# Expert rows stored with their gate, and gathers that add into the residual rows

**Trace summary.** How to read it: one execution, slowest core, us unless ns; L and a number is a source line. 1 busy time by engine, 2 the same in 40 slices (tenths; PEclk the granted TensorE clock), 3 DMA queues, 4 the chain that set the end, 5 groups by cost and what they waited for, 6 DMA issues and landing times.

```text
span 1433.1 us, 15187 instructions
## 1 busy us (share of the span) xinstructions
PE 1219.1 (85%) x5220; PEld 880.4 (61%) x5220; DVE 935.7 (65%) x1222; ACT 804.1 (56%) x1062; POOL 82.9 (6%) x150
## 2 busy tenths in 40 slices
PE   1789899999999999753699999999999999997850
PEld 1545464646566564532477877777777877776630
DVE  5296542444444342348388999888888898986638
ACT  1042135253443524420578888888888888875716
POOL 1000000000000000000000000000000000000013
PEclk9998699999999999775799999999999999999975
DMA  8935512121303010512499999999999999979657
GB/s 317 381 124 177 205 59 59 59 73 45 109 8 118 1 45 0 220 55 108 149 365 389 386 387 383 392 387 392 397 385 386 385 385 389 386 292 389 228 193 305
DMA packets 74709, 340.74 MB, mean 238 GB/s; under 512 B 10018, under 2 KB 10546, under 8 KB 47540
## 3 DMA queue, kind: packets, MB, share of 16 engines
q1 hardware_dynamic: 59028, 282.63, 51.5%
q0 software_dynamic: 9456, 35.13, 7.0%
q10 hardware_dynamic: 6192, 22.55, 3.9%
HBM read 300.97 MB, written 39.32 MB: 237 GB/s over the span
## 4 chain that ended last, share of the span: by engine, by line
PE 55%; ACT 18%; DVE 17%; issue 6%; DMA 3%; SPq 1%; ACTq 0%; DVEq 0%; POOL 0%
PE PJ L832 25%; PE PJ L657 9%; PE SC L776 8%; ACT rows_T L1023 7%; ACT expert_weights_high L1015 6%; PE PJ L681 4%; DVE rows_T_low L1479 3%; ACT rows_T_high L1027 2%; DVE expert_weights_low L1216 1%; DMA mixer_tiles<-in_w_ada 1%; PE PJ L694 1%; PE SC L635 1%; PE OB L664 1%; DVE mixer_tiles L1157 1%; DVE gate_rows L1157 1%
## 5 line engine op out<-in xcount | busy, mean ns | idle before, releaser
L1216 DVE TENSOR_TENSOR expert_weights_low<-expert_weights,expert_weights_high 128x2048 fp32r<-128x2048 f32 x210 | 469.0, 2289 | 37.8 <-ACT expert_weights_high L1015 37.8
L1015 ACT ACTIVATE expert_weights_high<-expert_weights 128x2048 fp32r<-128x2048 f32 x210 | 393.4, 1907 | 72.9 <-DVE expert_out L1493 29.4
L832 PE MATMUL PJ<-expert_weights_high,rows_T_high 128*128 128x512 f32 x560 | 223.4, 399 | 40.3 <-DVE rows_T_low L1479 40.3
L657 PE MATMUL PJ<-mixer_weights,mixer_tiles 128*128 128x512 f32 x512 | 234.3, 612 | 0.1
L832 PE MATMUL PJ<-expert_weights_high,rows_T_low 128*128 128x512 f32 x560 | 219.5, 392 | 0.0
L832 PE MATMUL PJ<-expert_weights_low,rows_T_high 128*128 128x512 f32 x560 | 219.0, 391 | 0.0
L657 PEld LDWEIGHTS PJ<-mixer_weights,mixer_tiles 128*128 128x128 f32 x512 | 98.2, 197 | 114.5 <-issue 113.3
L832 PEld LDWEIGHTS PJ<-expert_weights_high,rows_T_high 128*128 128x128 f32 x560 | 105.8, 189 | 68.2 <-issue 34.1
L832 PE MATMUL SC<-expert_weights_high,hidden_T_high 128*128 128x512 f32 x280 | 114.3, 408 | 8.6 <-DVE expert_weights_low L1216 7.0
L832 PEld LDWEIGHTS PJ<-expert_weights_high,rows_T_low 128*128 128x128 f32 x560 | 105.8, 189 | 22.8
L832 PEld LDWEIGHTS PJ<-expert_weights_low,rows_T_high 128*128 128x128 f32 x560 | 106.1, 189 | 21.1
(11 more groups left out here) (253 smaller groups left out, 1388.4 us busy)
## 6 DMA issues: line engine op xcount, KB each, us to landing
expert_weights<-in_w SPq DMA_DIRECT2D x210, 1024.0 KB, 7.7
mixer_weights<-in_w_ada SPq DMA_DIRECT2D x11, 2048.0 KB, 9.1
expert_out_scratch<-expert_out ACTq DMA_DIRECT2D x35, 512.0 KB, 5.9
mixer_tiles<-in_x SPq DMA_DIRECT2D x16, 512.0 KB, 4.1
mixer_weights<-in_w_in SPq DMA_DIRECT2D x4, 2048.0 KB, 17.3
expert_out_scratch<-zeros POOLq DMA_DIRECT2D x4, 2048.0 KB, 10.6
mixer_weights<-in_w_out SPq DMA_DIRECT2D x2, 2048.0 KB, 7.3
x_scratch<-mixer_tiles SPq DMA_DIRECT2D x8, 512.0 KB, 2.6
```

Source lines behind the costliest of these rows:

```text
L657: last = mm(acc[:, :], hTs[:, k, :], win[:, k, c0:c0 + HALF], start=(k == 0), stop=(k == KT - 1))
L832: last = mm(acc[:, :], lhs[:, k, :], rhs[:, k, cols], start=(k == 0 and m == 0), stop=(k == k_tiles - 1 and m == 2))
L1015: f(w_hi[:, n, half], raw[:, n, half], ACT.Copy).then_inc(hi_made[n], 1)
L1216: tt(w_lo[:, n, half], raw[:, n, half], w_hi[:, n, half].bitcast(F32), ALU.subtract).then_inc(lo_made[n], 1)
```

**Timings so far.**

| what | before |
|---|---|
| median of 3 runs | 1433.22 us (1432.31 to 1436.66) |
| the profiled execution: its own time, and the span of its trace | 1435.01 us, 1433.1 us |
| busy over the span: PE, DVE, ACT, GpSimd | 85%, 65%, 56%, 6% |
| loop, 900 to 1100 us: PE, DVE, ACT busy; DMA share | 190.26, 179.79, 169.64 of 200 us; 0.98 |
| extra blocks, 1310 to 1384 us: PE, DVE, ACT busy; DMA share | 61.25, 46.34, 39.71 of 74 us; 0.66 |
| tail, 1384 to 1433 us: PE, DVE, ACT busy; DMA share | 0.20, 31.79, 22.21 of 49 us; 0.74 |
| tail, DVE per tile: second row times gate and add, add residual, scale | 1280, 1224, 1286 ns |
| tail, ACT per tile: scale first row, square, root | 1146, 1054 + 186, 294 ns |
| tail: store of a tile, issue to landing | 3.8 us |
| DVE eviction of 128x512 times `g2` (tensor-tensor) | 681 to 687 ns |
| a DVE scalar-tensor-tensor of 128x512 with a column operand, in the mixer | 0.75 us |

**Task.**

```python
top_v, top_i = lax.top_k(e_sel, TOP_K_INNER)
gate = jax.nn.softmax(top_v, axis=-1) * p_grp[:, None]
expert = grp[:, None] * EXPERTS_PER_GROUP + top_i
...
    return (jax.nn.silu(xb @ w1[e]) * (xb @ w3[e])) @ w2[e]
...
y = y_pad.reshape(total, d)[dest] * wt[order][:, None].astype(h.dtype)
out = jnp.zeros((t, d), h.dtype).at[tok_sorted].add(y.astype(h.dtype))
...
x = x + g2 * hier_moe(h2, ...)
return rms_norm(x, final_gain)
```

**Modification.** A second table is made behind the first, the gate of every slot: 16 more DVE instructions, 16 more float32 matmuls of 48 columns, and a copy. The eviction of an expert block multiplies by the gate of its rows as well as by `g2`. The last gathers no longer fill two buffers per tile: they wait for the residual rows, and add into them in the DMA, first the 8 gathers of the first choices, then the 8 of the second, each behind the landing of the first in its tile. They have a check of their bounds. ACT's scaling and DVE's two additions per tile are gone; the norm reads the residual buffer and writes its result to another.

```diff
+        slot_gate = sb("block_gates", [P, NBLK])
...
-        fy1 = [big[:, (NT + 2 * i) * D:(NT + 2 * i + 1) * D] for i in range(NT)]
-        fy2 = [big[:, (NT + 2 * i + 1) * D:(NT + 2 * i + 2) * D] for i in range(NT)]
+        fo = [big[:, (NT + i) * D:(NT + i + 1) * D] for i in range(NT)]
...
+        block_gate = block_token
...
+            def add_rows(i, j, done):
+                pool.indirect_dma_start(out=fx[:, i, :], out_offset=None, in_=y_dram,
+                                        in_offset=bass.IndirectOffsetOnAxis(ap=sli[:, j, i:i + 1], axis=0),
+                                        bounds_check=NBLK * P - 1, oob_is_err=True, compute_op=ALU.add
+                                        ).then_inc(done[i], 16)
+
             pool.wait_ge(experts_left, 3)
+            pool.wait_ge(fx_in, 16)
             for i in range(NT):
-                for j, dst in enumerate((fy1, fy2)):
-                    pool.indirect_dma_start(out=dst[i], out_offset=None, in_=y_dram,
-                                            in_offset=bass.IndirectOffsetOnAxis(ap=sli[:, j, i:i + 1], axis=0)
-                                            ).then_inc(fy_in[i], 16)
+                add_rows(i, 0, fy1_in)
+            for i in range(NT):
+                pool.wait_ge(fy1_in[i], 16)
+                add_rows(i, 1, fy2_in)
...
             last.then_inc(table_mm, 1)
 
+            pe.wait_ge(gates_made, 1)
+            for m in range(2 * NT):
+                last = mm(OB[:, 0:NBLK], place_hot[:, m, :], block_gate[:, m, :], start=(m == 0),
+                          stop=(m == 2 * NT - 1))
+            last.then_inc(gate_mm, 1)
...
-            def scale_rows(i):
-                act.wait_ge(fy_in[i], 32)
-                f(fy1[i], fy1[i], ACT.Copy, scale=gt1[:, i:i + 1]).then_inc(y1_scaled, 1)
+                act.dma_start(out[0, i * P:(i + 1) * P, :], fo[i]).then_inc(out_out, 16)
 
             def rms(i):
-                act.wait_ge(x2_made, i + 1)
-                link(f(junk[:, :], fy1[i], ACT.Square, accum_out=fss[:, i:i + 1]))
+                act.wait_ge(fy2_in[i], 16)
+                link(f(junk[:, :], fx[:, i, :], ACT.Square, accum_out=fss[:, i:i + 1]))
...
             cp(idx[:, :], SC2[:, 0:NBLK]).then_inc(idx_made, 1)
+            gates = (gt1, gt2)
+            for i in range(NT):
+                for j in range(2):
+                    last = ts(block_gate[:, 2 * i + j, :], iota_blk[:, :], first_slot[:, j, i:i + 1],
+                              gates[j][:, i:i + 1], ALU.is_equal, ALU.mult)
+            last.then_inc(gates_made, 1)
+            dve.wait_ge(gate_mm, 1)
+            cp(slot_gate[:, :], OB[:, 0:NBLK]).then_inc(gates_made, 1)
+            dve.wait_ge(gates_made, 2)
...
-                tt(yb[par][:, 0:HALF], SC0[:, :], g2b[:, 0:HALF], ALU.mult)
-                tt(yb[par][:, HALF:D], SC1[:, :], g2b[:, HALF:D], ALU.mult).then_inc(dn_ev, 1)
+                gate = slot_gate[:, bass.ds(b, 1)]
+                stt(yb[par][:, 0:HALF], SC0[:, :], gate, g2b[:, 0:HALF], ALU.mult, ALU.mult)
+                stt(yb[par][:, HALF:D], SC1[:, :], gate, g2b[:, HALF:D], ALU.mult, ALU.mult).then_inc(dn_ev, 1)
...
-            def combine(i):
-                dve.wait_ge(y1_scaled, i + 1)
-                link(stt(fy1[i], fy2[i], gt2[:, i:i + 1], fy1[i], ALU.mult, ALU.add))
-                tt(fy1[i], fy1[i], fx[:, i, :], ALU.add).then_inc(x2_made, 1)
-
-            def finish(i):
+            for i in range(NT):
+                dve.wait_ge(fy2_in[i], 16)
                 dve.wait_ge(rms_made, i + 1)
                 link(v.reciprocal(frs[:, i:i + 1], frs[:, i:i + 1]))
-                stt(fy1[i], fy1[i], frs[:, i:i + 1], fgb[:, :], ALU.mult, ALU.mult).then_inc(fo_made, 1)
+                stt(fo[i], fx[:, i, :], frs[:, i:i + 1], fgb[:, :], ALU.mult, ALU.mult).then_inc(fo_made, 1)
```

More of the change, by code:

```diff
@@ L358, in trunk @@
         table_mm = sem("table_mm")
+        gates_made = sem("gates_made")
+        gate_mm = sem("gate_mm")
         idx_made = sem("idx_made")
@@ L381, in trunk @@
         y_out = [sem("y_out0"), sem("y_out1")]
-        fy_in = [sem("fy_in%d" % i) for i in range(NT)]
-        y1_scaled = sem("y1_scaled")
+        fy1_in = [sem("fy1_in%d" % i) for i in range(NT)]
+        fy2_in = [sem("fy2_in%d" % i) for i in range(NT)]
         fx_in = sem("fx_in")
@@ L386, in trunk @@
         fgb_in = sem("fgb_in")
-        x2_made = sem("x2_made")
         rms_made = sem("rms_made")
@@ L1114, in store_out @@
                 act.wait_ge(fo_made, i + 1)
-                act.dma_start(out[0, i * P:(i + 1) * P, :], fy1[i]).then_inc(out_out, 16)
-            def scale_rows(i):
-                act.wait_ge(fy_in[i], 32)
-                f(fy1[i], fy1[i], ACT.Copy, scale=gt1[:, i:i + 1]).then_inc(y1_scaled, 1)
+                act.dma_start(out[0, i * P:(i + 1) * P, :], fo[i]).then_inc(out_out, 16)
             def rms(i):
-                act.wait_ge(x2_made, i + 1)
-                link(f(junk[:, :], fy1[i], ACT.Square, accum_out=fss[:, i:i + 1]))
+                act.wait_ge(fy2_in[i], 16)
+                link(f(junk[:, :], fx[:, i, :], ACT.Square, accum_out=fss[:, i:i + 1]))
                 f(frs[:, i:i + 1], fss[:, i:i + 1], ACT.Sqrt, bias=eps[:, :], scale=1.0 / D).then_inc(rms_made, 1)
-            for i in range(NT + 2):
+            for i in range(NT + 1):
                 if i < NT:
[L1128 to L1132, removed]
+                    rms(i)
+                if i:
+                    store_out(i - 1)
         @block.vector
@@ L1554, in _ @@
             dve.wait_ge(fgb_in, 16)
-            dve.wait_ge(fx_in, 16)
-            def combine(i):
-                dve.wait_ge(y1_scaled, i + 1)
-                link(stt(fy1[i], fy2[i], gt2[:, i:i + 1], fy1[i], ALU.mult, ALU.add))
-                tt(fy1[i], fy1[i], fx[:, i, :], ALU.add).then_inc(x2_made, 1)
-            def finish(i):
+            for i in range(NT):
+                dve.wait_ge(fy2_in[i], 16)
                 dve.wait_ge(rms_made, i + 1)
                 link(v.reciprocal(frs[:, i:i + 1], frs[:, i:i + 1]))
-                stt(fy1[i], fy1[i], frs[:, i:i + 1], fgb[:, :], ALU.mult, ALU.mult).then_inc(fo_made, 1)
[L1567 to L1571, removed]
+                stt(fo[i], fx[:, i, :], frs[:, i:i + 1], fgb[:, :], ALU.mult, ALU.mult).then_inc(fo_made, 1)
 _INS = ["x", "c", "w_ada", "b_ada", "norm1_gain", "norm2_gain", "w_in", "a_v_gain", "a_w_s", "a_b_s", "b_w_alpha",
```

**Predicted.** The prediction took DMA to bound the expert loop and, after the change, the tail; 5.2 us ahead of the first block, 0.5 us for evictions and 2 us in the tail made 7.7 us more, 1441 us (1427 to 1453, 8 in 10).

**Outcome.** Run time went up by 1.3%.

The changed kernel takes 1453.01 us (median of 4 runs, 1452.07 to 1454.39) against 1433.72 us for the kernel before (4 runs, 1432.31 to 1436.66): 19.3 us more, a ratio of 1.0133 with a 95% interval of 1.0114 to 1.0151. It is slower, by 1.3%. The profiled execution took 1452.07 us, with a span of 1450.3 us.

A forecast was written before the change was run, and what follows sets the result against it.

The forecast's parts named there:

- Direction: Whole kernel: slower by over 0.3%, chance 0.53; within 0.3% 0.25; faster by over 0.3% 0.22.
- the tail's: Tail: adding gathers in place of DVE and ACT work move the end from 1433 to 1435, 2 us later.
- The delay ahead of the first block: Ahead of the first block: 3.3 us of DVE and 7.2 us of PE work start it 5.2 us later, never regained.
- The evictions' term: Expert loop: longer evictions hide beside DMA; three extra blocks in the chain of waits may pay 0.5 us together.
- The price of an adding gather: Tail: an adding gather also reads its destination row, three streams for two, 2.2 us each; 16 take 35 us.
- the case that the second read halves the pace: Tail: reading the row added to halves the gathers' pace, giving 1450 us; no separate chance given.
- The last landing: Tail: the last of 16 adding gathers lands near 1428, and the end comes at 1435.
- The way to the other side: Tail: adding gathers at plain pace win 9 us against 5.7 us lost ahead, 1430 us; no separate chance given.
- the 9 us: Tail: if adding cost nothing, the last gather lands near 1417 and the end comes at 1424, 9 us won.

**Why the prediction was wrong.**

**The main cause.** The 16 last gathers, now adding into the residual rows in SBUF, each hold the 16 DMA engines (the time that their packets take) for 2.72 us in place of 1.44 us. Together with the 8 stores that makes 54.2 us of DMA work between the first gather and the end, where the kernel before had 33.3 us, and the engines are full from some 3 us behind the first gather until the last lands (210 GB/s while gathers are alone; up to 406 GB/s before the change). With the addition alone taken out of the gathers the kernel took 1434.4 us against 1434.22 before and 1453.0 with it: some 19 us. With it in 8 of the 16 it took 1444.3 us, half way. Apart from the addition the change about evens out: the gate table costs 5.2 us ahead of the first expert block, and the tail with plain gathers is 5.4 us shorter than before.

**Direction: right; size: missed.** Forecast were 1441 us, 7.7 us more, with 1453 us as the upper end of the range; it was 1453.01 us, 19.3 us more. The term that was mis-sized is the tail's: 2 us more were forecast, and in the traces the stretch from PE's last product to the end grew by 13.9 us.

**The delay ahead of the first block was right.** It was said that the gate table's 16 DVE instructions and 32 PE passes hold the first block back by 5.2 us and that nothing gives it back. The traces show 12.86 us from token table to first product before and 18.03 after, 5.2 us more; DVE's 3.6 us and PE's 7.06 us were close to the 3.3 and 7.2 us reckoned. With table and gated eviction left out, some 7 us of the loss went. With the PE passes moved behind the first row transposes, where PE waits for ACT and DVE anyway, 18.0 us became 13.9.

**The evictions' term was not settled.** The evictions that also multiply by the gate were put at 0.5 us more; first to last product grew by 1.7 us in the trace, but kernels with the same evictions scatter over 2.3 us.

**The price of an adding gather was the step that failed.** It was reckoned at 2.2 us, three streams of bytes in place of two. It measured 2.72 us, 1.9 times the plain one: 16 times 0.52 us is 8.3 us. The prediction also named the case that the second read halves the pace, for 1450 us, 3 us under the measured time. That price, twice 1.44 us or 2.88 us, was near; that the total was so near is in part luck, as it left out the stores too.

The Trainium skill, page "DMA: Bandwidth & Descriptors", section "Rules for kernel authors", says that an accumulating DMA reads its destination and writes it later; the trace agrees in so far as there is a cost beyond a copy's, 2.72 against 1.44 us at equal counted bytes, and does not show what it is made of.

**The stores were left out of the tail's DMA time, a second miss.** The last landing was put at 16 times 2.2 us behind the first gather, 37.7 us with the latency, as if the stores of finished tiles ran elsewhere. They hold the same engines for 1.3 us each (10.6 us for 8), and six of the eight are issued before the last gather lands. It landed 49.7 us behind the issue of the first, 12 us more than forecast. Up to then the queues of the changed kernel show:

```profile
q0 software_dynamic: 2304, 8.39, 87.6%
q10 hardware_dynamic: 675, 2.50, 13.0%
```

The gathers had held the engines for 43.5 us, 8.3 more than reckoned, and the stores for 6.5 us. Together that is 14.8 us; packets' times overlap by some 5% of the 50 us that both queues show up to then, so 12 us on the clock fit, and the split between the two is no finer than that. Issuing the second gathers three tiles behind the first, so that stores can start 9 us sooner, left 1453.8 us, since the sum of DMA work stayed at 54.1 us.

The Trainium skill, the same page, section "Issuing engines are not separate DMA queues", states that DMAs from different engines run on the same 16 DMA engines and interleave; by that rule gathers issued by GpSimd and stores issued by ACT have to be summed. The trace bears it out: a store took 8.3 us from issue to landing (median of 8) beside adding gathers, and 3.8 us before the change.

**The way to the other side was not open even for free addition.** It was put at 1430 us: 9 us won in the tail against 5.7 lost ahead of it. With plain gathers in the same places the tail won 5.4 us, and the time was 1434.4 us, no different from before. DVE was the tail's limit before the change, but with 33.3 us of DMA work in 42.8 us DMA stood close behind it. With plain gathers in the new order the first tile was complete only 16.5 us behind the first gather, and from there the chain that ended last shows ACT and DVE in turns to the end, while the engines held 32.6 us of work in 36.6. So both the order of the gathers and the stores stood in the way of the 9 us; how much each took was not tried.

**What stays open.** Whether a second read in SBUF, the arithmetic or the write sets the 2.72 us was not tried. Neither was the evictions' cost by itself.

**What to carry to other kernels.**

Before work is handed from a compute engine to the DMA, sum the DMA time of the whole stretch, loads and stores of all queues, and reckon an adding gather of 128 rows of 4 KB at nearly twice a plain one (2.72 against 1.44 us here). DVE's 2.5 us and ACT's 1.15 us per tile were cheaper than the 2.6 us that two additions cost the DMA engines, because the stretch had only 9.5 us of idle DMA time. Small work put on PE right ahead of a loop delays the first tile by as much as it reaches past what that tile waits for anyway, if the tile stands behind it in PE's order: here table and passes ended 10.6 us behind the token table, the rows were there after 5.5, and it cost 5.2 us. Put behind the first transposes it hid all but 1.0 us.

**What the hardware showed that was not expected.**

- An indirect DMA that adds float32 rows from DRAM into SBUF (128 rows of 4 KB) holds the 16 engines for 2.72 us per 512 KB, a plain one for 1.39 to 1.44 us. With full engines the trace counts 210 GB/s against 406 GB/s, so the counted bytes do not show the extra load, and only the busy share does.
- The addition also lengthens GpSimd's own record of the gather, from 1.01 to 1.56 us with nothing else changed. Plain gathers without a bounds check, in another order, had 0.94 us. At one adding gather per 1.86 us against 2.72 us of DMA time, the issue was not the limit: the last gather was in flight for 21.7 us.
